# Splitting each weight block into high and low parts in two halves of 512 columns

**Profile.** How to read it: one execution, slowest core, us unless ns; L and a number is a source line. 1 busy time by engine, 2 the same in 40 slices (tenths; PEclk the granted TensorE clock), 3 DMA queues, 4 the chain that set the end, 5 groups by cost and what they waited for, 6 DMA issues and landing times. The chain is left out here.

```text
span 3821.4 us, 48345 instructions
## 1 busy us (share of the span) xinstructions
PE 3494.9 (91%) x18386; PEld 2917.0 (76%) x18386; DVE 1929.1 (50%) x2799; ACT 1100.9 (29%) x2020; POOL 1331.9 (35%) x682
## 2 busy tenths in 40 slices
PE   7799997888999999999989999789898999999996
PEld 3577775777778888888867777678687888888885
DVE  3027653876743443344471684387674443344447
ACT  2211243674341111111143113367624111111114
POOL 1445744301253232323363574340025232323222
PEclk7899998999999999999999999899999999999998
DMA  6466645642011111111015774563201111111101
GB/s 238 180 223 220 200 156 165 136 119 81 12 45 45 34 45 34 35 44 37 30 52 201 237 215 160 169 153 101 87 23 45 34 45 34 39 39 35 43 23 55
DMA packets 285239, 369.52 MB, mean 97 GB/s; under 512 B 17111, under 2 KB 202181, under 8 KB 283750
## 3 DMA queue, kind: packets, MB, share of 16 engines
q1 hardware_dynamic: 211826, 212.63, 19.2%
q10 hardware_dynamic: 73204, 153.88, 11.8%
HBM read 276.53 MB, written 81.53 MB: 94 GB/s over the span
## 5 line engine op out<-in xcount | busy, mean ns | idle before, releaser
L768 POOL TENSOR_TENSOR RH<-RAW,ONE 128x1024 fp32r<-128x1024 f32 x200 | 388.4, 1942 | 1498.7 <-PE PS L927 684.7
L927 PE MATMUL PS<-HH,RH 128*128 128x512 f32 (+1 forms) x2752 | 621.9, 370 | 75.3 <-POOL RL L772 27.3
L772 POOL TENSOR_TENSOR RL<-RAW,RH 128x1024 fp32r<-128x1024 f32 x240 | 576.5, 2405 | 162.1 <-ACT RH L1885 146.3
L927 PEld LDWEIGHTS PS<-HH,RH 128*128 128x128 f32 x2752 | 475.4, 196 | 195.7 <-issue 91.8
L927 PE MATMUL PS<-HL,RH 128*128 128x512 f32 (+1 forms) x2752 | 588.5, 357 | 0.0
L927 PE MATMUL PS<-HH,RL 128*128 128x512 f32 (+1 forms) x2752 | 581.4, 354 | 0.0
L2529 DVE SCALAR_TENSOR_TENSOR XT<-PS,ADA,XT 128x512 f32<-128x512 f32 (+1 forms) x704 | 454.1, 663 | 243.9 <-PE PS L1400 240.3
L927 PEld LDWEIGHTS PS<-HL,RH 128*128 128x128 f32 x2752 | 469.6, 192 | 75.4
L927 PEld LDWEIGHTS PS<-HH,RL 128*128 128x128 f32 x2752 | 462.7, 189 | 71.3
L2060 ACT ACTIVATE RB<-PS 128x512 f32<-128x512 f32 (+1 forms) x192 | 101.0, 526 | 1390.4 <-PE PS L927 1390.4
L2513 DVE TENSOR_TENSOR PS<-PS,RB 128x512 f32<-128x512 f32 (+1 forms) x192 | 117.2, 610 | 745.6 <-ACT RB L2060 745.6
(11 more groups left out here) (257 smaller groups left out, 4531.1 us busy)
## 6 DMA issues: line engine op xcount, KB each, us to landing
RAW<-in_w_mlp_dram SPq DMA_DIRECT2D x128, 512.0 KB, 3.9
ADW<-in_w_ada_dram ACTq DMA_DIRECT2D x80, 512.0 KB, 5.9
RAW<-const_dram SPq DMA_DIRECT2D x52, 512.0 KB, 4.1
RAW<-in_w_in_dram SPq DMA_DIRECT2D x44, 512.0 KB, 4.8
z_scratch<-ZST ACTq DMA_DIRECT2D x40, 256.0 KB, 2.8
x_scratch<-XT SPq DMA_DIRECT2D x4, 2560.0 KB, 12.8
QH<-q_hi SPq DMA_DIRECT2D x32, 320.0 KB, 9.3
QL<-q_lo SPq DMA_DIRECT2D x32, 320.0 KB, 10.4
```

The lines of the kernel that those rows point to most:

```text
L768: nc.gpsimd.tensor_tensor(RH[:, s, :], RAW[:, p, :], ONE[:].broadcast_to([128, 1024]), ALU.mult)\
L772: nc.gpsimd.tensor_tensor(RL[:, s, :], RAW[:, p, :], RH[:, s, :].bitcast(F32), ALU.subtract)\
L927: mm = pe.matmul(out, w[:, s, k * 128:(k + 1) * 128], m(k), start=(n == 0 and k == 0), stop=(n == 2 and k == KT - 1))
```

**Timings so far.**

| what | before |
|---|---|
| median of 3 runs | 3832.4 us (3828.39 to 3833.4) |
| the profiled execution: time / span | 3824.12 us / 3821.4 us |
| TensorE matmuls (PE) busy | 3494.9 us, 91% |
| GpSimd (POOL) busy | 1331.9 us, 35%, 682 instructions |
| VectorE (DVE) / ScalarE (ACT) busy | 1929.1 us, 50% / 1100.9 us, 29% |
| mean granted TensorE clock | 0.958 |

**Reference program.**

```python
def _layer(x, cond, pl, lambda_init, rope=None, ctx_kv=None):
    ada = (jax.nn.silu(cond) @ pl['w_ada'] + pl['b_ada']).astype(x.dtype)
    sh1, sc1, g1, sh2, sc2, g2 = jnp.split(ada[:, None, :], 6, axis=-1)
    h = x * (1 + sc1) + sh1
    y, k, v = _token_mixers(h, pl, lambda_init, rope, ctx_kv)   # h @ w_in; long convolution, local
                                                                # convolution, attention; @ w_out
    x = _layer_norm(DEEPNORM_ALPHA * x + g1 * y, pl['ln1_g'], pl['ln1_b'])
    h = x * (1 + sc2) + sh2
    m = jnp.square(jax.nn.relu(h @ pl['w_mlp1'])) @ pl['w_mlp2']
    x = _layer_norm(DEEPNORM_ALPHA * x + g2 * m, pl['ln2_g'], pl['ln2_b'])
    return x, k, v
```

**Modification.** The multiplication and the subtraction of each block are each issued as two instructions of 512 columns. Both halves of the multiplication come first, each with its own signal; the first half of the subtraction waits for the first, the second half for the second. The signal `blk_ready` is given by the last half, as before. For the blocks whose high part ScalarE writes, the subtraction alone is in two halves, and both follow the one wait for ScalarE.

```diff
-        hi_split = signal("hi_split", BLOCKS - HIGHS)
+        hi_split = signal("hi_split", 2 * (BLOCKS - HIGHS))
@@ split(l, b, i, per_i)
+                first, second = slice(0, 512), slice(512, 1024)
+                own = b if b < B_HIGH else b - HIGHS
                 if B_HIGH <= b < B_OUT:
                     pool.wait_ge(hi_scalar.sem, hi_scalar.at(l, b + 1 - B_HIGH))
                 else:
-                    nc.gpsimd.tensor_tensor(RH[:, s, :], RAW[:, p, :], ONE[:].broadcast_to([128, 1024]), ALU.mult)\
-                      .then_inc(hi_split.sem, 1)
-                    own = b if b < B_HIGH else b - HIGHS
-                    pool.wait_ge(hi_split.sem, hi_split.at(l, own + 1) + i * per_i)
-                nc.gpsimd.tensor_tensor(RL[:, s, :], RAW[:, p, :], RH[:, s, :].bitcast(F32), ALU.subtract)\
+                    for part in (first, second):
+                        nc.gpsimd.tensor_tensor(RH[:, s, part], RAW[:, p, part], ONE[:].broadcast_to([128, 512]), ALU.mult)\
+                          .then_inc(hi_split.sem, 1)
+                    pool.wait_ge(hi_split.sem, hi_split.at(l, 2 * own + 1) + i * (2 * per_i))
+                nc.gpsimd.tensor_tensor(RL[:, s, first], RAW[:, p, first], RH[:, s, first].bitcast(F32), ALU.subtract)
+                if not B_HIGH <= b < B_OUT:
+                    pool.wait_ge(hi_split.sem, hi_split.at(l, 2 * own + 2) + i * (2 * per_i))
+                nc.gpsimd.tensor_tensor(RL[:, s, second], RAW[:, p, second], RH[:, s, second].bitcast(F32), ALU.subtract)\
                   .then_inc(blk_ready.sem, 1)
```

**Predicted.** The prediction took TensorE to bound the kernel; 2.2 us for 13 waits for low parts and perhaps 1 us for queued blocks made about +3 us on 3832.4, so 3835 us, range 3827 to 3842.

**After the run.** Change in run time: -0.41%.

| | before | after |
|---|---|---|
| median, us | 3831.65 (8 runs, 3821.57 to 3834.93) | 3815.52 (8 runs, 3810.2 to 3819.71) |
| ratio | | 0.9959, 95% interval 0.9948 to 0.997 |
| profiled execution: time / span, us | 3824.12 / 3821.4 | 3814.52 / 3812.7 |
| POOL busy, us | 1331.9 | 1396.3 |
| DVE busy, us | 1929.1 | 1914.5 |

The kernel is 16.1 us (0.42%) faster; 3835 us with a range of 3827 to 3842 had been forecast. GpSimd works 64 us more. VectorE, whose instructions were not touched, works 15 us less, and that is the trail.

A forecast was written before the change was run, and what follows sets the result against it.

The forecast's parts named there:

- TensorE bounds the kernel, and in the MLP a slower split costs nothing: MLP: GpSimd sits idle 631.6 us, in 29 waits of up to 24 us, until TensorE gives a slot back.
- Nearly nothing to hide between multiplication and subtraction: GpSimd's split: the subtraction starts 0.07 us after the multiplication's 1.90 us end, so hiding that wait gains almost nothing.
- A block takes about 0.2 us longer: GpSimd's split: halving adds 0.13 us each to multiplication and subtraction, less 0.07 us; transform blocks get 0.13 us longer.
- 13 waits of TensorE for low parts, 2.2 us together, and 1 us for queued blocks: Added cost: 7 projection waits x 0.2, 6 inverse-transform waits x 0.13; perhaps 1 us for blocks queued at start and layer seams.
- The order of work, the transfers and the slots stay: Whole kernel: the change was said to leave work order, transfers and ring slots as they are; no size given.
- The sum: Whole kernel: 2.2 us for TensorE's waits plus perhaps 1 us for queued blocks, about +3 us on 3832.4, under 0.1%.
- The strongest way to a faster end: GpSimd's multiplication: next half covers a write drain, 0.3 us a block, some 30 exposed blocks, 3823 us; faster by over 0.2%: 0.08.

**Why the prediction was wrong.**

**The main cause of the outcome.** Halving GpSimd's instructions shortened the waits of VectorE for GpSimd. Instructions of VectorE with two SBUF operands stood still until the running GpSimd instruction was all but done: the instruction that mixes the two softmax maps in attention, 1.55 us by itself, took up to 3.73 us before and up to 2.54 us after, and TensorE's waits for it fell from 17.3 to 10.5 us. With nearly all the splits beside attention left out, none of these 80 instructions was stretched, and the kernel was 12.8 us faster than before. Two places make the gain: halving only the 16 output-projection blocks, most of them split beside attention, gave 7.1 us; halving only the six blocks that are split between the layers, where VectorE sums features, gave 8.9 us; together 16.0 of the 16.1 us. Each has an interval of 4 to 5 us to either side, and halving all but the output-projection blocks gave 6.4 us, so how the gain divides between them is rough. The place between the layers rests on its run times and on three profiles: with whole blocks TensorE stood 6.2 and 6.7 us for VectorE's sums in two of them, and in the one of the kernel before it did not.

**"TensorE bounds the kernel, and in the MLP a slower split costs nothing": right.** GpSimd still waits 620.9 us there for TensorE.

**"Nearly nothing to hide between multiplication and subtraction": right.** The gap was 0.07 us. With halves but the subtraction held back until the whole high part was written, the kernel was as fast (15.5 us under the kernel before).

**"A block takes about 0.2 us longer": right.** 4.49 us after, 4.32 us before, 0.17 us.

**"13 waits of TensorE for low parts, 2.2 us together, and 1 us for queued blocks": small, as said.** These waits went from 62.9 to 63.7 us, 0.8 us more in one pair of profiles, too little to tell from chance.

**"The order of work, the transfers and the slots stay": true, and the step that failed.** It was taken to mean that nothing else moves. The sum held only those that wait for GpSimd through a semaphore, and put VectorE at nothing without a reason. VectorE waits here through none, so no row of waits names GpSimd for it: the wait lies inside VectorE's busy time. This missing term turned a forecast loss of 3 us into a gain of 16.1 us. The rows were there before the change: a one-column scalar that takes 219 ns in the median and 2,389 ns at the longest, a mixing of 1,552 ns that took 3,733.

**The strongest way to a faster end was a wrong one.** It was the end of a multiplication's write, hidden under the next half, worth 0.3 us a block and ending at 3823 us. No block got shorter. The result lies even beyond it, and the range, built around the cost of a block alone, was too narrow.

**What to carry to other kernels.**

The length of one GpSimd instruction is a cost for VectorE, apart from GpSimd's total: where both run side by side and VectorE is on the path, cut GpSimd's elementwise work into shorter instructions, even at 4% more time for each block. Moving it to where VectorE reads PSUM may serve as well, as those instructions were not stretched (754 ns at the longest), but no run tried it. To see it before, set the longest duration of a VectorE instruction beside its median: an excess about as long as a GpSimd instruction is a wait that no semaphore shows. A gain of this kind is to be looked for where TensorE waits for VectorE, not where it waits for GpSimd. The excess alone is no measure of it: the 16 subtractions on VectorE that write low parts in the transforms (`ML<-FPM,MH`) fell from 33.3 to 21.1 us together, more than any other, and the matmuls around them took 120.0 us before and 118.9 after.

**What the runs showed of the hardware.**

In attention the exclusion works in both directions and by turns: a multiplication of 1.89 us took 3.14 us beside a mixing of VectorE, and the next mixing 3.72 us behind a subtraction of 2.35 us.

It isn't always one instruction that VectorE waits for. In the kernel after, a copy of 512 columns, 0.43 us when undisturbed, took 6.40 us while GpSimd's instructions followed each other without a pause. It ended only behind the first one that left a short gap, after five others had gone by:

```profile
1943.44 6.40 DVE L2564 COPY ACC<-XT 128x512 f32<-128x512 f32 x1
```

```profile
1942.83 1.27 POOL L791 TENSOR_TENSOR HL<-HT,HH 128x512 fp32r<-128x512 f32 x1
1944.05 1.27 POOL L803 TENSOR_TENSOR ACC<-ACC,SQ 128x512 f32<-128x512 f32 x1
1945.27 1.27 POOL L791 TENSOR_TENSOR HL<-HT,HH 128x512 fp32r<-128x512 f32 x1
1946.49 1.27 POOL L803 TENSOR_TENSOR ACC<-ACC,SQ 128x512 f32<-128x512 f32 x1
1947.71 1.27 POOL L791 TENSOR_TENSOR HL<-HT,HH 128x512 fp32r<-128x512 f32 x1
1948.93 0.62 POOL L800 TENSOR_TENSOR ACC<-SQ,ONE 128x256 f32<-128x256 f32 x1
1949.70 7.59 POOL L803 TENSOR_TENSOR ACC<-ACC,SQ 128x256 f32<-128x256 f32 x7
```

In the kernel before, the same copy took 0.94 us:

```profile
1945.72 0.94 DVE L2559 COPY ACC<-XT 128x512 f32<-128x512 f32 x1
```

The eight profiles show these two cases alone: 6.40 to 6.42 us in three, 0.94 us in five. With whole blocks between the layers, TensorE waited for the sums in the two profiles where the copy was held up for long (6.2 and 6.7 us) and not in the one with 0.94 us; with halves it did not wait even behind a copy of 6.40 us. What decides between the two cases was not tried. The Trainium skill, "SBUF — State Buffer", section "Who interferes with whom", says that whoever issues first gets the pair for the whole instruction; here the measurement differs, since the copy let GpSimd instructions pass that started after it.
